# Weights in 16 KB rows, and two reads moved up on VectorE and ScalarE, in a two-layer hybrid decoder kernel

### What does this kernel compute?

```python
# T = 2048 tokens, D = 1024, 2 layers; per layer:
proj = x @ w_in                              # 1024 -> 3608 columns
dn_q, dn_k, dn_v, dn_z, dn_b, dn_a, g_q, g_k, g_v, g_z, g_r = split(proj)
# Gated DeltaNet, 4 heads x 128: silu(causal_conv4(q, k, v)), l2norm(q, k)
G = cumsum(g)                                # g from dn_a, per head
lower = eye + strict(k_beta @ k.T * decay)   # decay = exp(G_i - G_j)
u, w = triangular_solve(lower, [v * beta, k_beta * exp(G)])
attn = q @ k.T * decay
v_new = u - w @ S
o_n = (q * exp(G)) @ S + attn @ v_new
S = S * exp(g_last) + (k * exp(g_last - G)).T @ v_new
# GLA, 4 heads: log_f = log_sigmoid(g_r @ w2 + b) / 16, a decayed state likewise
o = concat(rms_norm(o_dn) * silu(dn_z), rms_norm(o_gla) * silu(g_z))
x = layer_norm(alpha * x + o @ w_out)
```

### What was edited?

All large weights are put by numpy, ahead of the launch, into slabs in which each of the 128 partitions has one run of 8 x 512 floats (16 KB) in HBM; before, a slab was read as 1024 runs of 512 floats out of the wider matrix. The narrow columns and the second gate matrix get layouts of their own and are loaded by one DMA each for both layers, in place of two and one per layer. On VectorE the three operations on the cumulative sums move ahead of attn and the first V; on ScalarE the copies of T1s and Ms move ahead of the two copies into TT.

```diff
-    w_in_d = din("w_in", [DEPTH, D, D_IN])
+    w_d = din("w_slabs", [DEPTH, NSLAB, 128, KC, 512])
+    w8_d = din("w8_t", [128, DEPTH, KC, 24])
-    w2_d = din("gla_gate_w2", [DEPTH, 16, 256])
+    w2_d = din("gla_gate_w2_t", [16, DEPTH, 256])
-    w_out_d = din("w_out", [DEPTH, D, D])
...
             def load_w(l, s):
-                if s < WO0_:
-                    src = w_in_d[l].rearrange("(k p) c -> p k c", p=128)[:, :, SLAB_COLS[s]:SLAB_COLS[s] + 512]
-                else:
-                    src = w_out_d[l].rearrange("(k p) c -> p k c", p=128)[:, :, (s - WO0_) * 512:(s - WO0_ + 1) * 512]
-                e.dma_start(out=w_slab(l, s), in_=src).then_inc(w_in[(NSLAB * l + s) % NSLOT], 16)
+                e.dma_start(out=w_slab(l, s), in_=w_d[l, s]).then_inc(w_in[(NSLAB * l + s) % NSLOT], 16)
...
-            for l in layers:
-                wl = w_in_d[l].rearrange("(k p) c -> p k c", p=128)
-                e.dma_start(out=w8[:, l, :, 0:8], in_=wl[:, :, 2048:2056]).then_inc(S["w8_in"], 16)
-                e.dma_start(out=w8[:, l, :, 8:24], in_=wl[:, :, 3592:3608]).then_inc(S["w8_in"], 16)
-                e.dma_start(out=w2[:, l, :], in_=w2_d[l]).then_inc(S["w2_in"], 16)
+            e.dma_start(out=w8[:], in_=w8_d).then_inc(S["w8_in"], 16)
+            e.dma_start(out=w2[:], in_=w2_d).then_inc(S["w2_in"], 16)
...
                 if has_p:                                    # ScalarE
+                    e.wait_ge(S["mt_filled"], n + 1)
+                    e.copy(out=T1s, in_=h4(I[0][0:64, 0:256]))
+                    e.copy(out=Ms, in_=h4(I[1][0:64, 0:256])).then_inc(S["mt_ready"], 1)
                     e.wait_ge(S["x64_ready"], n + 1)
                     for lo in (0, 64):
                         e.copy(out=TT[lo:lo + 64, n % 2, :, lo:lo + 64], in_=XF[lo:lo + 64])
-                    e.wait_ge(S["mt_filled"], n + 1)
-                    e.copy(out=T1s, in_=h4(I[0][0:64, 0:256]))
-                    e.copy(out=Ms, in_=h4(I[1][0:64, 0:256])).then_inc(S["mt_ready"], 1)
...
                     tt(vp[:, n % 2], h4(tb[:, 512:1024]), col4(Ec[:, 12:16]), ALU.mult).then_inc(S["kvp_ready"], 1)
+                if has_m:                                    # VectorE
+                    e.wait_ge(*a_filled("CUM", it))
+                    e.wait_ge(S["neglbr_ready"], m + 1)
+                    bank = a_bank("CUM", it)
+                    stt(cc[:], bank[:, 0:4], -1.0, neglbr[:], ALU.mult, ALU.subtract).then_inc(S["cc_ready"], 1)
+                    e.tensor_copy(out=ein[:, 0:8], in_=bank[:, 0:8])
+                    e.wait_ge(S["cc_ready"], m + 1)
+                    tt(ein[:, 8:12], bank[:, 4:8], cc[:], ALU.add).then_inc(a_sem("CUM", it, "read"), 1)
+                if has_p:
                     e.wait_ge(S["qk_filled"], n + 1)
                     tt(attn[:, n % 2], h4(I[1][:, :]), ET[:], ALU.mult).then_inc(S["attn_ready"], 1)
...
-                if has_m:
-                    e.wait_ge(*a_filled("CUM", it))
...
-                    tt(ein[:, 8:12], bank[:, 4:8], cc[:], ALU.add).then_inc(a_sem("CUM", it, "read"), 1)
```

More of the change, by code:

```diff
@@ L334, in scaled_params @@
                 e.tensor_scalar(out=nA[:], in0=nA[:], scalar1=-1.0, scalar2=None, op0=ALU.mult).then_inc(S["nA_ready"], 1)
-                e.wait_ge(S["w8_in"], 32 * DEPTH)
+                e.wait_ge(S["w8_in"], 16)
                 e.tensor_scalar(out=w8[:, :, :, 0:4], in0=w8[:, :, :, 0:4], scalar1=-1.0, scalar2=None,
@@ L688, in pe_prog @@
                     if it == -1:
-                        e.wait_ge(S["w2_in"], 16 * DEPTH)
+                        e.wait_ge(S["w2_in"], 16)
                     e.wait_ge(*a_read("GR", it - 1))
@@ L1227, in _prep_inputs @@
     f = lambda a: np.ascontiguousarray(np.asarray(a, dtype=np.float32))
+    w_in = np.asarray(inputs["w_in"], dtype=np.float32).reshape(DEPTH, KC, 128, D_IN).transpose(0, 2, 1, 3)
+    w_out = np.asarray(inputs["w_out"], dtype=np.float32).reshape(DEPTH, KC, 128, D).transpose(0, 2, 1, 3)
+    slabs = [w_in[..., c:c + 512] for c in SLAB_COLS] + [w_out[..., 0:512], w_out[..., 512:1024]]
+    w8 = np.concatenate([w_in[..., 2048:2056], w_in[..., 3592:3608]], axis=-1)
     return {
         "x": f(inputs["x"][b]),
-        "w_in": f(inputs["w_in"]),
+        "w_slabs": f(np.stack(slabs, axis=1)),
+        "w8_t": f(w8.transpose(1, 0, 2, 3)),
         "conv_wt": f(np.asarray(inputs["conv_w"]).reshape(DEPTH, 4, 12, 128).transpose(3, 0, 2, 1)),
@@ L1233, in _prep_inputs @@
         "dn_dt_bias": f(inputs["dn_dt_bias"]),
-        "gla_gate_w2": f(inputs["gla_gate_w2"]),
+        "gla_gate_w2_t": f(np.asarray(inputs["gla_gate_w2"]).transpose(1, 0, 2)),
         "gate_b_t": f(np.asarray(inputs["gla_gate_b"]).reshape(DEPTH, 2, 128).transpose(2, 0, 1)),
         "norm_g_t": f(np.stack([np.asarray(inputs["dn_norm_g"]).T, np.asarray(inputs["gla_norm_g"]).T], axis=1)),
-        "w_out": f(inputs["w_out"]),
         "ln_g": f(inputs["ln_g"]),
```

### Where does the old version spend its time?

The page is one execution under the profiler, slowest core; times in us unless marked ns, Lnnn a source line. Parts: engine busy times, 40 slices in busy tenths (PEclk is TensorE's granted clock), DMA queues, the critical chain, the costliest instruction groups (busy, mean ns, idle before and its releaser), DMA issues.

```text
span 1230.2 us, 50392 instructions; the slowest of 8 cores (1212.3 to 1230.2 us)
## 1 busy us (share of the span) xinstructions
PE 1111.0 (90%) x19824; PEld 814.6 (66%) x19824; DVE 682.2 (55%) x1546; ACT 668.0 (54%) x1909; POOL 557.7 (45%) x875
## 2 busy tenths in 40 slices
PE   3679999999999999988989999999999999999873
PEld 2567676767777776666757777677777767676441
DVE  0124555566665646655555655646666565656554
ACT  1336555556655565555545655566465655555542
POOL 9534354445544444543535544454545345444222
PEclk9789999999999999989989999999999999999886
DMA  9996011111011111167154121111111011111100
GB/s 123 153 167 89 11 45 46 39 44 46 11 46 45 45 46 40 43 79 113 45 89 95 25 67 45 45 45 45 38 35 39 19 37 37 36 37 37 37 37 35
DMA packets 38292, 66.32 MB, mean 54 GB/s; under 512 B 6800, under 2 KB 25264, under 8 KB 38064
## 3 DMA queue, kind: packets, MB, share of 16 engines
q0 software_dynamic: 27552, 27.38, 16.8%
q1 hardware_dynamic: 10512, 35.72, 8.1%
HBM read 73.69 MB, written 16.78 MB: 74 GB/s over the span
## 4 chain that ended last, share of the span: by engine, by line
PE 60%; DVE 13%; issue 11%; ACT 10%; POOL 3%; DMA 2%; DVEq 0%; ACTq 0%; POOLq 0%
PE A L518 39%; PE I L518 12%; DMA w<-w_in 2%; PE P L518 2%; DVE V L1025 2%; DVE og L1028 2%; PE RO L518 2%; ACT L866 2%; ACT og L866 1%; PE A L853 1%; ACT ET L866 1%; DVE gB L1135 1%; PE TB L812 1%; DVE S L1028 1%; PE RA L518 1%
## 5 line engine op out<-in xcount | busy, mean ns | idle before, releaser
L518 PE MATMUL A<-xT,w 128*128 128x256 bf16 (+1 forms) x2176 | 278.8, 277 | 20.6 <-DMA w<-w_in 12.2
L518 PEld LDWEIGHTS A<-xT,w 128*128 128x128 bf16 (+1 forms) x2176 | 201.0, 99 | 58.0 <-issue 29.6
L518 PE MATMUL A<-w,xT 128*128 128x512 bf16 (+1 forms) x1024 | 197.6, 331 | 5.1 <-POOL w L336 3.7
L288 POOL TENSOR_TENSOR dgw<-ident,convw 128x1024 fp32r<-128x1024 f32 x96 | 182.0, 1895 | 0.0
L518 PEld LDWEIGHTS A<-w,xT 128*128 128x128 bf16 x1024 | 80.8, 98 | 80.6 <-issue 11.3
L518 PE MATMUL A<-raw,dgw 128*128 128x256 f32 x768 | 117.4, 296 | 12.6 <-issue 7.3
L518 PE MATMUL A<-w,oT 128*128 128x512 bf16 x512 | 125.3, 389 | 3.4 <-ACT oT L866 2.4
L518 PE MATMUL I<-V 32*32 32x32 f32 (+1 forms) x7168 | 102.3, 203 | 26.0 <-DVE V L1025 14.3
L518 PEld LDWEIGHTS I<-V 32*32 32x32 f32 x7168 | 87.8, 108 | 46.8 <-issue 41.3
L518 PEld LDWEIGHTS A<-raw,dgw 128*128 128x128 f32 x768 | 100.1, 194 | 19.5 <-issue 18.0
L1028 DVE SCALAR_TENSOR_TENSOR xr<-xr,A 128x512 f32<-128x512 f32 x64 | 44.0, 688 | 110.4 <-PE A L518 110.4
(11 more groups left out here) (179 smaller groups left out, 2392.2 us busy)
## 6 DMA issues: line engine op xcount, KB each, us to landing
xr<-x SPq DMA_DIRECT2D x32, 512.0 KB, 3.8
w<-w_in POOLq DMA_DIRECT2D x14, 1024.0 KB, 24.0
xa<-x POOLq DMA_DIRECT2D x32, 256.0 KB, 4.1
x<-xr SPq DMA_DIRECT2D x16, 512.0 KB, 2.8
y<-xr SPq DMA_DIRECT2D x16, 512.0 KB, 2.6
w<-w_out POOLq DMA_DIRECT2D x4, 1024.0 KB, 39.1
lng<-ln_g SPq DMA_DIRECT2D x2, 512.0 KB, 8.6
lnb<-ln_b SPq DMA_DIRECT2D x2, 512.0 KB, 11.1
```

The lines of the kernel that those rows point to most:

```text
L288: return e.tensor_tensor(out=out, in0=in0, in1=in1, op=op)
L518: return e.matmul(out, lhsT=lhsT, rhs=rhs, start=start, stop=stop)
```

### What were the times without the change?

| what | value |
|---|---|
| median of 3 runs | 1232.81 us |
| the profiled execution, time | 1231.72 us |
| its span (slowest core, core 4) | 1230.2 us |
| spans of the 8 cores | 1212.3 to 1230.2 us |
| TensorE busy | 1111.0 us (90%) |
| VectorE / ScalarE / GpSimd busy | 682.2 / 668.0 / 557.7 us |
| mean granted TensorE clock, core 4 | 0.968 |
| DMA, queue of the casting loads | 27552 packets, 27.38 MB |

### Did it help?

Run time went down by 0.78%.

The changed kernel takes 1219.92 us (median of 4 runs, 1218.72 to 1221.86); the kernel before took 1231.53 us beside it (4 runs). The ratio is 0.9922, with a 95% interval of 0.9902 to 0.9941: faster by 0.8%, or 9.6 us by that ratio (the medians lie 11.6 us apart). The prediction said 1223 us.

A forecast was written before the change was run, and what follows sets the result against it. The prediction took TensorE to bound the steady state. From 1232.8 us it subtracted 8.4 for the start and 1 for longer rows, with 0 for the moves, giving 1223.4; it predicted 1223 us, range 1213 to 1229.

The forecast's parts named there:

- 8.4 us at the start: First 50 us: TensorE's first matmul on the narrow weights starts at 32 in place of 40.4 us, 8.4 us gained.
- 1 for the long rows: Start and layer boundary: longer weight rows may add a gain of a microsecond or two, entered in the sum as 1.
- 0 for the moves: Steady state: earlier cumulative sums on VectorE and join's copies on ScalarE gain 0 us, give or take 3.
- The place: The gain lies in the first 50 us, where TensorE stands 5.6 us for the small weights, until 40.4.
- I estimate that they land near 30 us: Start: 24-column weights, among 4223 packets under 512 B from 30 to 41 us, become 128 long rows landing near 30.
- 3.4 us off the queue: Start: GpSimd issues two DMAs in place of six for the small weights, about 3.4 us less on its queue.
- let the convolutions end near 32: Start: the first convolutions, paced by GpSimd, end near 32 us in place of 34.8.
- The way to end slower: VectorE meets unfilled cumulative sums; 32x32 levels slip 0.5 us in each of 32, costing 16 us, about 1240; slower: 0.05.

### Why was the prediction right, and which terms were off?

The main cause of the gain is the start. With all weights in the new layout and neither move, the kernel was 0.37% faster (ratio 0.9963, 0.9948 to 0.9978; 4.5 us), and TensorE began the first main iteration 5.6 us earlier in the mean of the cores (61.6 to 56.0 us). Most of the rest is the VectorE move, which shortens one iteration at the end: both moves alone gave a ratio of 0.9978 (0.9965 to 0.9991; 2.7 us), and iteration 30 fell from 32.2 to 30.5 us.

The prediction's gain of 9.4 us (1232.8 to 1223.4) came close to the measured 9.6, but partly by luck: its terms for the layout, 8.4 us at the start and 1 for the long rows, were too large beside the 4.5 us of the layout without the moves, and its 0 for the moves too small beside their 2.7.

- **The place was right.** The prediction put the gain ahead of the first main iteration, in TensorE's wait for the narrow weights. TensorE's first matmul on them moved from 40.1 to 34.5 us in the mean of the cores.
- **The cause given for it was too simple.** The step that failed is "I estimate that they land near 30 us", with 8.4 us for it. It read DMA engines that are full with 4223 short packets as 10 us of DMA time to be won. Bytes are the better measure: with the narrow weights alone put into the new layout, 1.69 MB moved from 30 to 41 us on core 4 where 1.27 had, so by my estimate the short pieces had displaced 0.42 MB, which at the 153 GB/s of that run is 2.7 us. The matmul then came 3.0 us earlier in the mean of the cores.
- **The long rows were worth what was said, but in another way.** The prediction gave them "a microsecond or two" at the start and the layer boundary. They alone gave a ratio of 0.9986 (0.9975 to 0.9997), 1.7 us, and brought the same matmul forward by 2.1 us. The narrow weights stand in the queue behind three slabs, and with long rows the mean of the cores moved 1.67 MB from 10 to 20 us where it had moved 1.46. But the mean core kept almost nothing of this: over the timed executions the mean of the eight cores' spans was 1220.9 us before (29 executions) and 1220.5 with the long rows alone (10), beside 1217.8 with the narrow weights alone (10). What fell is the slowest core's distance above that mean, from 5.4 to 4.0 us. With the narrow weights alone it stayed at 5.7, and with the whole change it was 3.6 (7 executions). Why the cores end closer together is not shown; in the profile with the long rows alone they also lay closer at the layer boundary (185.2 to 187.5 us, 179.8 to 191.2 before), but one profile of the whole change shows them wider there (181.6 to 189.3).
- **A rule that would have called the rows worthless.** The Trainium skill, "DMA: Bandwidth & Descriptors", section "Specifications", puts the smallest transfer for line rate at 512 B. For the narrow columns, in pieces of 32 and 64 B, the trace agrees: 115 GB/s moved with them, 153 without. By that rule alone rows of 2 KB would already be at line rate; the 1.46 against 1.67 MB differ from it, and the measurement decides. Which step of a DMA the longer rows save, no run here shows.
- **GpSimd's queue was overvalued, and the end came out.** The prediction took 3.4 us off the queue and let the convolutions end near 32. With the narrow weights alone they ended 2.2 us earlier (35.2 to 33.0 us). The long rows alone, whose issues are shorter too, brought 3.0 us, which the prediction did not count. With the whole change they ended at 31.1 and 32.0 us in two profiled executions.
- **Some of the start may be given back.** Iteration 0 lasted 38.7 us after and 37.8 before, and 39.0 with the layout alone. It holds TensorE stalls that the profile names "issue" (5.4 us before and 7.4 after on core 4); why they grow is open. The whole change profiled again gave 38.2 us, and so did a kernel with the weights loaded as before, so the size is not settled.
- **The moves were not worth zero.** The prediction gave them 0 us, give or take 3, since no matmul of a full iteration waited for ScalarE's E. That holds where it was read: iterations 18 to 29 changed by 0.4 us in all. The step left out the end of the run, where TensorE has no projections of a later pair of chunks left (on core 4 32 projection matmuls in iteration 30, 96 or 104 in each of the four before). In iteration 30 ScalarE waited 3.92 us for its E on core 4, and 2.12 with the sums read first; the 1.8 us were on the path, since the mean of the cores took 1.7 us less for the iteration. With only the sums moved up and the join's copies left alone, iteration 30 was as short (30.6 us).
- **The way to end slower hardly occurred.** The prediction's danger was that VectorE meets the sums unfilled in many iterations. With the whole change cc follows vp's start by 0.6 us, the time that vp itself takes before the next instruction starts, in 234 of 248 readings on the eight cores. The other 14 came 0.2 to 1.5 us later, all in iterations 0, 1 and 16, where the two layers begin.

The mean core gained 7.7 us between the two profiled executions, and the medians of the timed runs lie 11.6 apart. The profile of before was one in which the slowest core stood out, 8.5 us above the mean; over 41 timed executions of that kernel it was 5.5. When the whole change was timed again its ratio was 0.9926 (0.9901 to 0.9951). Whether the whole gains more than its parts (0.9941 as the product of layout and moves) is not settled.

### What carries over to other kernels?

Price short DMA pieces by the bytes that they displace, not by how busy the DMA engines look: full engines with 1.27 MB where 1.69 fit means some 3 us lost out of 11. A load that stands behind others in a queue starts to land earlier when those get quicker, so look at all that is ahead of it; but follow the gain to the end of the run, in the mean core and in the slowest one apart. And judge a reordering on an idle engine in the first and last iterations too; a wait that a full TensorE hides in 30 iterations is on the path where TensorE has run out of work.

### What did the runs show of the hardware?

- The issue of a casting slab load cost GpSimd 0.94 us as 1024 rows and 0.55 us as 128 rows of the same bytes.
- Rows of 16 KB in place of 2 KB moved 1.67 MB in place of 1.46 in 10 us (10 to 20 us, means of the eight cores), while all eight cores loaded weights, and 1.62 in place of 1.56 in the next 10 us.
- Pieces of 32 and 64 B among the slabs held the DMA to 1.27 MB in 11 us on core 4; with the same weights in long rows it moved 1.69.
